# First feed-forward of a two-block kernel: the order of products in its first weight chunk, and of the scalings and low parts of its input

## The chip, the cores and the metric

The kernel runs on one core of one Trainium2 chip. The metric is device time in microseconds (us). The profile is of one execution on that core.

## The reference, cut to what matters

The program computes two transformer-like blocks one after the other on 512 tokens of width 1024. The first block is a state-space mixer beside a sparse attention, then a feed-forward; the second is a pair of recurrent mixers with a modulation computed from a condition vector, then a convolutional feed-forward. The change lies in the first block's feed-forward:

```
x  = x + merged @ w_out
h2 = rmsnorm(x, norm2_g)                            # x * rsqrt(mean(x*x)) * norm2_g
x  = x + square(relu(h2 @ w_up)) @ w_down           # w_up 1024 x 4096, w_down 4096 x 1024
```

In the second block, `mod = silu(c) @ w_mod + b_mod` (and the same for the context's condition) is a product of one row of 1024 with a 1024 x 6144 matrix. It does not depend on the first block, and the kernel computes it during the first feed-forward.

## The kernel before, in words

Activations are kept transposed: features on the 128 partitions in `DT` = 8 slices, the 512 tokens along the free dimension. A matmul multiplies a 128x128 piece of weights with one slice of 128x512 and adds into one PSUM bank; 8 slices make an output tile of 128 features x 512 tokens. In the first feed-forward each fp32 operand is split into a high part, a rounded copy (fp32r), and a low part, the rest. A product is then three matmuls: high weight x high input, high weight x low input, low weight x high input. The function `product` issues these three per slice (its matmul is line 1405).

Weights come in chunks of 1 MB, 128x2048 elements, with 16 pieces: 8 slices for each of two output tiles (m = 0, 1). So a chunk is 2 x 8 x 3 = 48 matmuls. SyncE loads chunks into the two slots of `ring` (line 668). A load may start when the slot's former chunk has been split: ScalarE casts `ring` to `w_hi` (`high`, line 2036), and VectorE subtracts to get `w_lo` (`low`, line 2843), which counts up `split_ready`.

The up projection of the first half, `up1_0`, is 4 rounds of two chunks on TensorE (`wide`, called with name up1_0). Around its first chunk the engines do the following, each in its own program order:

- VectorE finishes the residual sum. ScalarE computes rstd, the inverse root of the mean square (Ln and Exp, lines 1861 and 1862, each with a table load). VectorE then scales slice after slice, h_new = x * norm2_g * rstd (line 2925), and ScalarE casts each to the high part `hT_hi` (line 2115, counting `h_hi_ready`). VectorE subtracts to get `h_lo` (line 2929, counting `h_ready`). In its order, scaling c stands ahead of low part c - 1.
- Chunk 0 of `up1_0` has been split before. Chunk 1 is cast by ScalarE behind the eight casts of h, and split by VectorE behind the eight low parts.
- ScalarE next computes the inverse root for the context (`xc_root`, 128x256, again lines 1861 and 1862), and GpSimd, which waits for it, multiplies the 8 slices of the context with it (line 974). GpSimd then issues the loads of `w_mod` pieces (line 979).
- For each output tile ScalarE takes the ReLU out of PSUM (line 2126) and squares it to the high part of the activation (2128). VectorE squares it too in fp32 (2473, a helper's line) and subtracts to get the low part `act_lo` (2971).
- Ahead of each tile's square VectorE does a part of the modulation, `weigh`: 4 products of a 128x256 piece of `w_mod` with one value per partition, for one of the two conditions, adding up (lines 2954 for the first, 2956). After two such groups TensorE sums over the partitions with four one-column matmuls (`take`, line 1436, trace name rstd for their input, which is a reused place). `take` stands in TensorE's order behind each chunk: behind chunk 0 it waits for `weigh` k = 0 and k = 1, and chunk 1 comes only behind it.

Semaphores alone order the engines against each other; each engine's own order is the program's. Before, `wide` lets TensorE wait for `h_ready` slice by slice in the first tile of chunk 0 of every round. The count is reached in the first round, so the waits have effect only there.

Of the kernel before, what the change touches and what calls it, by code (L numbers as in the profile page):

```python
# [8 lines left out]
ALU = mybir.AluOpType  # L9
# [3 lines left out]
P = 128  # L13
T, C, D = 512, 256, 1024
S = C + T
TT, CT, DT = T // P, C // P, D // P
# [59 lines left out]
T0, C0 = offsets(TILES), offsets(CHUNK_OF)  # L76
BANKS, SLOTS = 4, 2
# [24 lines left out]
BOTH_MODS = 2 * DT // 2  # L102
# [7 lines left out]
SPLIT0 = {name: C0[name] - C0["merge"] for name in ("merge", "out1", "up1_0", "down1_0", "up1_1", "down1_1")}  # L110
# [131 lines left out]
def two_block_program(nc, a, out):  # L242
    ctx = ExitStack()
    with ctx:
# [8 lines left out]
        def sem(name):  # L253
# [25 lines left out]
        xT = sb("xT", [P, DT, T])  # L279
        hT_hi, = parts(hT_hi=(DT, T))  # L280
# [3 lines left out]
        rstd = sb("rstd", [P, T])  # L284
# [5 lines left out]
        act_hi, act_lo, h_lo, w_hi, w_lo = parts(act_hi=(FT // 2, T), act_lo=(FT // 2, T), h_lo=(DT, T),  # L290
                                                 w_hi=(SLOTS, DT * 2 * P), w_lo=(SLOTS, DT * 2 * P))
# [86 lines left out]
        h_new = area(8 * K, DT, T)  # L378
# [75 lines left out]
        acc = banks[:BANKS]  # L454
# [41 lines left out]
        acc_full = sem("acc_full")  # L496
# [5 lines left out]
        rstd_ready, h_ready = sem("rstd_ready"), sem("h_ready")  # L502
# [27 lines left out]
        h_new_ready, h_hi_ready = sem("h_new_ready"), sem("h_hi_ready")  # L530
        hi_ready, split_ready, split_used = sem("hi_ready"), sem("split_ready"), sem("split_used")
# [36 lines left out]
        for h in range(2):  # L568
# [8 lines left out]
            for k in range(2):  # L577
                n = ("re", "im")[(h + k) % 2]
# [17 lines left out]
        def value(part):  # L596

            return part.bitcast(F32)
# [53 lines left out]
        def vcol(name, k=0):  # L652
            return vec[:, VEC[name] + k:VEC[name] + k + 1]
# [432 lines left out]
        def _(pe):  # L1086
# [45 lines left out]
            for c in range(DT + BANKS - 1):  # L1132
                t = T0["x"] + c
                if c < DT:
                    claim(t)
                    for m in range(TT):
                        ins = flip(acc[t % BANKS][:, m * P:(m + 1) * P], x_tok[:, m, c * P:(c + 1) * P])
# [5 lines left out]
                k = c - BANKS + 1  # L1143
# [6 lines left out]
            t = T0["params"]  # L1150
# [3 lines left out]
            for k in range(3):  # L1154
                ins = flip(v[:, VEC1 + 32 * k:VEC1 + 32 * (k + 1)], vrows[0:32, 2 + k, :], 32)
# [19 lines left out]
            for m in range(8):  # L1175
                t = T0["kernel"] + m
# [260 lines left out]
                                        one[:], start=True, stop=True)  # L1437
                ins.then_inc(mod_taken, 1)

            def wide(name, x, rounds, ready=None, mods=None):  # L1440

                n, q, t = C0[name], SPLIT0[name], T0[name]
                with pe.Fori(0, rounds) as i:
                    for c in range(2):
                        pe.wait_ge(split_ready, q + c + 1 + 2 * i)
                        for m in range(2):
                            b = t + 2 * c + m
                            claim(b, i)
                            w = [(k, slice((2 * k + m) * P, (2 * k + m + 1) * P)) for k in range(DT)]
                            product(acc[b % BANKS][:], w, x, n + c, i, m == 0, True, True, ready if c + m == 0 else None)\  # L1450
                                .then_inc(acc_full, 1)
                        if mods:
                            take(*mods[:1], c, mods[1], i)
# [12 lines left out]
            def looped(name, src, rounds):  # L1466
                with pe.Fori(0, rounds) as i:
                    for k in range(2):
                        linear(T0[name] + 2 * k, C0[name] + k, src, i=i, tile_rounds=1, slot_rounds=1)

            for h in range(2):
                wide(f"up1_{h}", (hT_hi, h_lo), 4, (h_ready, DT), (6 * h, BOTH_MODS * (1 + h)))
                n, q, t = C0[f"down1_{h}"], SPLIT0[f"down1_{h}"], T0[f"down1_{h}"]
                pe.wait_ge(act_ready, 2 + (h + 1) * FT // 2)
                with pe.Fori(0, 2) as i:
                    for c in range(4):
                        pe.wait_ge(split_ready, q + c + 1 + 4 * i)
                        for m in range(2):
                            b = t + c // 2 * 2 + m
                            if c % 2 == 0:  # L1480
                                claim(b, i)
                            w = [(k + c % 2 * DT, slice((2 * k + m) * P, (2 * k + m + 1) * P)) for k in range(DT)]
                            ins = product(acc[b % BANKS][:], w, (act_hi, act_lo), n + c, i, m == 0, c % 2 == 0, c % 2 == 1)
                            if c % 2:
                                ins.then_inc(acc_full, 1)
                        if c % 2:
                            take(6 * h + 4, c // 2, 4 * h, i)
# [981 lines left out]
        def _(ve):  # L2469
            step = Steps(ve, dve_step)  # L2470

            def product(out, x, y):
                return ve.tensor_tensor(out, x, y, ALU.mult)  # L2473
# [446 lines left out]
            add_square(DT - 1, DT + 6)  # L2920
            residual_done("out1")
            ve.wait_ge(rstd_ready, 2)
            for c in range(DT + 1):
                if c < DT:
                    ve.scalar_tensor_tensor(h_new[:, c, :], xT[:, c, :], vcol("norm2_g", c), rstd[:], ALU.mult, ALU.mult)\
                      .then_inc(h_new_ready, 1)
                if c:
                    ve.wait_ge(h_hi_ready, c)
                    ve.tensor_tensor(h_lo[:, c - 1, :], h_new[:, c - 1, :], value(hT_hi[:, c - 1, :]), ALU.subtract)\  # L2929
                      .then_inc(h_ready, 1)  # L2930
            low(C0["up1_0"] + 1, SPLIT0["up1_0"] + 1)
            free(ve, act_ready, 2)
            free(ve, mod_taken)
# [459 lines left out]
```

## Time and profile before

| what | us |
|---|---|
| median of 3 runs (lowest, highest) | 1928.28 (1926.69, 1928.95) |
| the profiled execution, its own time | 1929.19 |
| its span, first to last instruction | 1927.4 |
| TensorE matmul busy | 1816.8 (94%) |
| VectorE busy | 1128.8 (59%) |
| ScalarE busy | 695.2 (36%) |
| GpSimd busy | 457.8 (24%) |
| ring loads of w_up, 512 KB each: median from issue to landing | 4.7 |
| mean granted TensorE clock, share of full speed | 0.971 |

Positions are microseconds from the start of the span. The engines are named PE (TensorE matmul), PEld (TensorE weight load), DVE (VectorE), ACT (ScalarE), POOL (GpSimd) and SPq (SyncE's issue of DMAs). L1405 is line 1405 of the kernel. Several buffers share one large tile called arena in the names. `bank` is a PSUM bank. PEclk 1.00 is 2.4 GHz and 0.50 is 1.2 GHz.

### The profile page before, as it was taken

The numbers are of one execution on the slowest core, as the hardware profiler recorded it, in microseconds if no ns is written. First come the engines' busy times: TensorE is split into PE (matmuls) and PEld (weight loads), VectorE is DVE, ScalarE is ACT, GpSimd is POOL, SyncE is SP. The second block draws the span as 40 slices with busy tenths as digits, with TensorE's granted clock in tenths as the row PEclk, the third lists the DMA queues.
The fourth block names the chain that finished last, engine by engine and source line by source line (L and its number), as shares of the span: only waits on it lengthen the run. The fifth ranks groups of instructions, "written<-read, shape, count | busy, mean of one in ns | idle before, by whom it ended". The sixth has DMA issues, their size and how long they took to land.

```text
span 1927.4 us, 20620 instructions
## 1 busy us (share of the span) xinstructions
PE 1816.8 (94%) x7237; PEld 1244.3 (65%) x7237; DVE 1128.8 (59%) x2140; ACT 695.2 (36%) x1132; POOL 457.8 (24%) x443
## 2 busy tenths in 40 slices
PE   6998898999988999999999989999999799999996
PEld 3546633378776878887845455656566388888885
DVE  5959543244447755675524055666673487777776
ACT  3253555333344321332242143535361433333234
POOL 2732100030012100010000113131320165556552
PEclk9998799999998999999999999999999899999999
DMA  4264200043333544554303212121110324332411
GB/s 124 87 123 110 77 0 1 17 133 88 111 110 120 177 140 141 164 174 147 115 2 88 55 33 55 40 48 45 44 44 23 98 68 130 100 98 73 124 44 44
DMA packets 184811, 164.42 MB, mean 85 GB/s; under 512 B 17559, under 2 KB 168787, under 8 KB 184715
## 3 DMA queue, kind: packets, MB, share of 16 engines
q1 hardware_dynamic: 172363, 123.99, 22.0%
q0 software_dynamic: 11808, 39.29, 7.0%
q8 instruction: 45, 0.74, 0.2%
q14 instruction: 35, 0.29, 0.1%
q10 hardware_dynamic: 560, 0.12, 0.0%
HBM read 153.73 MB, written 4.21 MB: 82 GB/s over the span
## 4 chain that ended last, share of the span: by engine, by line
PE 74%; DVE 13%; issue 5%; ACT 3%; DMA 2%; POOL 1%; SPq 1%; POOLq 0%; DVEq 0%; ACTq 0%
PE bank L1405 27%; PE bank L1751 18%; PE bank L1513 9%; PE bank L1527 4%; DVE arena L2473 2%; PE bank L1345 2%; PE bank L1359 2%; PE bank L1632 2%; PE bank L1301 1%; DMA arena<-arena 1%; PE bank L1640 1%; PE bank L1591 1%; PE bank L1554 1%; SPq L686 1%; DVE arena L3203 1%
## 5 line engine op out<-in xcount | busy, mean ns | idle before, releaser
L3339 DVE SCALAR_TENSOR_TENSOR arena<-bank,ffn_taps,arena 128x441 f32<-128x441 f32 (+2 forms) x352 | 220.1, 686 | 87.0 <-ACT arena L2433 87.0
L1513 PE MATMUL bank<-hT,ring 128*128 128x512 f32 x448 | 198.4, 597 | 0.0
L2843 DVE TENSOR_TENSOR w_lo<-ring,w_hi 128x2048 fp32r<-128x2048 f32 x52 | 119.2, 2291 | 124.8 <-ACT w_hi L2036 120.7
L1405 PE MATMUL bank<-h_lo,w_hi 128*128 128x512 f32 x448 | 177.8, 397 | 3.0 <-DVE w_lo L2843 1.7
L2036 ACT CAST w_hi<-ring 128x2048 fp32r<-128x2048 f32 x52 | 98.8, 1900 | 187.1 <-PE bank L1405 187.1
L1405 PE MATMUL bank<-hT_hi,w_hi 128*128 128x512 f32 x384 | 156.2, 407 | 4.8 <-DVE h_lo L2929 4.8
L1513 PEld LDWEIGHTS bank<-hT,ring 128*128 128x128 f32 x448 | 84.4, 192 | 98.1 <-issue 97.8
L1056 POOL TENSOR_TENSOR w_lo<-ring,w_hi 128x2048 fp32r<-128x2048 f32 x22 | 104.6, 4756 | 177.2 <-ACT w_hi L2407 121.9
L1405 PE MATMUL bank<-act_hi,w_hi 128*128 128x512 f32 x352 | 139.2, 395 | 4.7 <-DVE act_lo L2971 4.7
L1751 PE MATMUL bank<-hT_hi,w_hi 128*128 128x512 f32 x336 | 133.2, 396 | 0.0
L1405 PE MATMUL bank<-act_lo,w_hi 128*128 128x512 f32 x352 | 133.0, 393 | 0.0
L1751 PE MATMUL bank<-hT_hi,w_lo 128*128 128x512 f32 x336 | 133.0, 396 | 0.0
L1751 PE MATMUL bank<-h_lo,w_hi 128*128 128x512 f32 x336 | 132.4, 394 | 0.0
L979 POOL DMA_DIRECT2D arena<-in_w_mod x48 | 36.0, 750 | 301.7 <-DVE rstd L2956 298.2
L2956 DVE SCALAR_TENSOR_TENSOR rstd<-arena,silu_c,rstd 128x256 f32<-128x256 f32 x224 | 103.2, 490 | 4.3
L1405 PE MATMUL bank<-hT_hi,w_lo 128*128 128x512 f32 x256 | 103.4, 404 | 0.0
L1405 PE MATMUL bank<-act_hi,w_lo 128*128 128x512 f32 x256 | 100.8, 394 | 0.0
L1405 PEld LDWEIGHTS bank<-h_lo,w_hi 128*128 128x128 f32 x448 | 85.5, 191 | 22.7 <-issue 3.5
L1405 PEld LDWEIGHTS bank<-hT_hi,w_hi 128*128 128x128 f32 x384 | 73.3, 191 | 23.2 <-issue 4.9
L1405 PEld LDWEIGHTS bank<-act_hi,w_hi 128*128 128x128 f32 x352 | 66.8, 190 | 18.6 <-issue 4.9
L2433 ACT ACTIVATE arena<-bank,ffn_taps 128x512 f32<-128x512 f32 x44 | 30.0, 685 | 127.4 <-PE bank L1751 120.7
L1405 PEld LDWEIGHTS bank<-act_lo,w_hi 128*128 128x128 f32 x352 | 66.9, 190 | 13.9
(488 smaller groups left out, 3623.0 us busy)
## 6 DMA issues: line engine op xcount, KB each, us to landing
ring<-in_w_up SPq DMA_DIRECT2D x76, 512.0 KB, 4.7
arena<-in_w_mod POOLq DMA_DIRECT2D x48, 512.0 KB, 4.3
ring<-in_w_in SPq DMA_DIRECT2D x72, 256.0 KB, 3.2
ring<-in_w_down SPq DMA_DIRECT2D x32, 512.0 KB, 4.0
ring<-in_w_in SPq DMA_DIRECT2D x30, 512.0 KB, 4.2
arena<-in_w_down SPq DMA_DIRECT2D x22, 512.0 KB, 4.2
ring<-in_w_out SPq DMA_DIRECT2D x8, 512.0 KB, 3.9
ring<-in_w_out SPq DMA_DIRECT2D x16, 256.0 KB, 3.0
```

What stands on the lines that cost most here:

```text
L1056: pool.tensor_tensor(w_lo[:, j % 2, :], ring[:, j % 2, :], value(w_hi[:, j % 2, :]), ALU.subtract)\
L1345: ins = pe.matmul(o[:, 0:T - b * P], kk[:, m, g, b * P:(b + 1) * P], q_ext[g][:, h % HPG, b * P:], start=True, stop=True)
L1359: ins = pe.matmul(o[:, b * P:], v_tok[:, m, b, g * HD:(g + 1) * HD], probT[:, s % 4, 0:T - b * P], start=False, stop=j == PARTS - 1)
L1405: ins = pe.matmul(out, u[:, n % SLOTS, cols], v[:, k, :], start=start and k == w[0][0] and m == 0, stop=stop and k == w[-1][0] and m == 2)
L1513: ins = pe.matmul(o, w[:, k, :], src[:, k, 0:n], start=k == 0, stop=k == DT - 1)
L1527: ins = pe.matmul(o[:], src, w, start=k == 0, stop=k == DT - 1)
L1632: ins = pe.matmul(o[:, d * (P + 1):(d + 1) * (P + 1)], weight(d, s, b), ml_v[:, s, i, :], start=s == srcs[0], stop=s == srcs[-1])
L1751: ins = pe.matmul(out, u[:, at:at + P], v[:, k, :], start=n == 0 and m == 0, stop=n == len(tiles) - 1 and m == 2)
L2036: sc.copy(w_hi[:, n % SLOTS, :], ring[:, n % SLOTS, :]).then_inc(hi_ready, 1)
L2843: ve.tensor_tensor(w_lo[:, n % SLOTS, :], ring[:, n % SLOTS, :], value(w_hi[:, n % SLOTS, :]), ALU.subtract)\
L2956: ins = ve.scalar_tensor_tensor(total, w, by, total, ALU.mult, ALU.add)
L3339: return ve.scalar_tensor_tensor(o[:, ys, xs], x[:, yt, xt], ffn_taps[:, at:at + 1], o[:, ys, xs], ALU.mult, ALU.add)
```

## The change

On TensorE, chunk 0 of the first round leaves the loop and becomes `wide_first`. It first issues the products with the high part of h for both tiles: per slice the high and the low weight, tile 0 with a wait for the slice's cast (`h_hi_ready`), then tile 1. Behind them come the products with the low part of h, 8 for tile 0 with a wait for `h_ready` per slice, then 8 for tile 1. The two tiles' banks are open at the same time. Chunk 1 of the first round follows with its two `take`s in a loop of one pass, and `wide` does the rounds from 1 on. No number of products changes. On VectorE the eight scalings come first, and the eight low parts behind them; then the split of chunk 1 as before. The waits for `h_ready` are gone from `wide`, in the second half (up1_1) too.

```
-            def wide(name, x, rounds, ready=None, mods=None):
+            def wide(name, x, rounds, ready=None, mods=None, first=0):
                 n, q, t = C0[name], SPLIT0[name], T0[name]
-                with pe.Fori(0, rounds) as i:
+                with pe.Fori(first, rounds) as i:
...
+            def wide_first(name, mods):
+                n, q, t = C0[name], SPLIT0[name], T0[name]
+                pe.wait_ge(split_ready, q + 1)
+                for m in range(2):
+                    claim(t + m)
+                    for k in range(DT):
+                        if m == 0:
+                            pe.wait_ge(h_hi_ready, k + 1)
+                        for u in (w_hi, w_lo):
+                            ins = pe.matmul(acc[(t + m) % BANKS][:], u[:, n % SLOTS, (2 * k + m) * P:(2 * k + m + 1) * P],
+                                            hT_hi[:, k, :], start=k == 0 and u is w_hi, stop=False)
+                            if m + k == 0 and u is w_hi:
+                                ins.then_inc(split_used, 1)
+                for m in range(2):
+                    for k in range(DT):
+                        if m == 0:
+                            pe.wait_ge(h_ready, DT + k + 1)
+                        ins = pe.matmul(acc[(t + m) % BANKS][:], w_hi[:, n % SLOTS, (2 * k + m) * P:(2 * k + m + 1) * P],
+                                        h_lo[:, k, :], start=False, stop=k == DT - 1)
+                    ins.then_inc(acc_full, 1)
+                with pe.Fori(0, 1) as i:
+                    take(*mods[:1], 0, mods[1], i)
+                    pe.wait_ge(split_ready, q + 2)
+                    for m in range(2):
+                        b = t + 2 + m
+                        claim(b)
+                        w = [(k, slice((2 * k + m) * P, (2 * k + m + 1) * P)) for k in range(DT)]
+                        product(acc[b % BANKS][:], w, (hT_hi, h_lo), n + 1, i, m == 0, True, True).then_inc(acc_full, 1)
+                    take(*mods[:1], 1, mods[1], i)
+
             for h in range(2):
-                wide(f"up1_{h}", (hT_hi, h_lo), 4, (h_ready, DT), (6 * h, BOTH_MODS * (1 + h)))
+                mods = 6 * h, BOTH_MODS * (1 + h)
+                if h == 0:
+                    wide_first("up1_0", mods)
+                wide(f"up1_{h}", (hT_hi, h_lo), 4, None, mods, 1 - h)
...
             ve.wait_ge(rstd_ready, 2)
-            for c in range(DT + 1):
-                if c < DT:
-                    ve.scalar_tensor_tensor(h_new[:, c, :], xT[:, c, :], vcol("norm2_g", c), rstd[:], ALU.mult, ALU.mult)\
-                      .then_inc(h_new_ready, 1)
-                if c:
-                    ve.wait_ge(h_hi_ready, c)
-                    ve.tensor_tensor(h_lo[:, c - 1, :], h_new[:, c - 1, :], value(hT_hi[:, c - 1, :]), ALU.subtract)\
-                      .then_inc(h_ready, 1)
+            for c in range(DT):
+                ve.scalar_tensor_tensor(h_new[:, c, :], xT[:, c, :], vcol("norm2_g", c), rstd[:], ALU.mult, ALU.mult)\
+                  .then_inc(h_new_ready, 1)
+            for c in range(DT):
+                ve.wait_ge(h_hi_ready, c + 1)
+                ve.tensor_tensor(h_lo[:, c, :], h_new[:, c, :], value(hT_hi[:, c, :]), ALU.subtract).then_inc(h_ready, 1)
             low(C0["up1_0"] + 1, SPLIT0["up1_0"] + 1)
```

## Rows read from the trace of the kernel before

**Rows 1.** The page: engines (busy, share of span) and the chain by engine.

```profile
PE 1816.8 (94%) x7237; PEld 1244.3 (65%) x7237; DVE 1128.8 (59%) x2140; ACT 695.2 (36%) x1132; POOL 457.8 (24%) x443
...
PE 74%; DVE 13%; issue 5%; ACT 3%; DMA 2%; POOL 1%; SPq 1%; POOLq 0%; DVEq 0%; ACTq 0%
```

**Rows 2.** The chain of waits in order of time: start us, us, what.

```profile
587.51 1.81 ACT w_hi L2036
...
601.00 13.74 PE bank L1405 x48
...
615.08 11.31 PE bank L1405 x48
626.39 0.34 PE bank L1436 x4
626.73 11.31 PE bank L1405 x48
```

**Rows 3.** Timeline, TensorE: start, us, operation, count, idle before and its releaser.

```profile
580.02 0.77 PE L1405 MATMUL bank<-hT_hi,w_hi 128*128 128x512 f32 x1 [4.54 <-DVE h_lo L2929]
...
594.46 0.39 PE L1405 MATMUL bank<-hT_hi,w_lo 128*128 128x512 f32 x1
600.00 1.00 PE L1436 MATMUL bank<-one,rstd 128*128 128x1 f32 x4 [5.15 <-DVE rstd L2956]
```

**Rows 4.** Timeline, VectorE.

```profile
527.04 4.90 DVE L2882 TENSOR_TENSOR act_hi<-arena,h_lo 128x512 fp32r<-128x512 f32 x8 [0.68 <-ACT h_lo L2096]
...
577.74 1.42 DVE L2925 SCALAR_TENSOR_TENSOR arena<-xT,vec,rstd 128x512 f32<-128x512 f32 x2 [3.94 <-ACT rstd L1862]
...
587.54 0.69 DVE L2929 TENSOR_TENSOR h_lo<-arena,hT_hi 128x512 fp32r<-128x512 f32 x1
589.35 2.29 DVE L2843 TENSOR_TENSOR w_lo<-ring,w_hi 128x2048 fp32r<-128x2048 f32 x1 [1.12 <-ACT w_hi L2036]
...
592.22 1.88 DVE L2956 SCALAR_TENSOR_TENSOR rstd<-arena,silu_c,rstd 128x256 f32<-128x256 f32 x3
...
596.30 3.54 DVE L2956 SCALAR_TENSOR_TENSOR rstd<-arena,silu_c,rstd 128x256 f32<-128x256 f32 x4
...
611.43 2.04 DVE L2956 SCALAR_TENSOR_TENSOR rstd<-arena,silu_c,rstd 128x256 f32<-128x256 f32 x4
```

**Rows 5.** Timeline, ScalarE.

```profile
578.53 1.28 ACT L2115 CAST hT_hi<-arena 128x512 fp32r<-128x512 f32 x2 [0.82 <-DVE arena L2925]
...
586.89 0.62 ACT L2115 CAST hT_hi<-arena 128x512 fp32r<-128x512 f32 x1 [0.64 <-DVE arena L2925]
587.41 1.90 ACT L2036 CAST w_hi<-ring 128x2048 fp32r<-128x2048 f32 x1
```

**Rows 6.** Stretches: us, PE busy (matmuls recorded), PEclk, DMA share, GB/s.

```profile
579.32:585.80 6.48, 5.78 (x14) 0.50 0.00 0
...
600.00:606.13 6.13, 6.13 (x17) 0.50 0.60 191
```

**Rows 7.** Timeline, SyncE's issues of ring loads.

```profile
555.76 0.93 SPq L668 DMA_DIRECT2D ring<-in_w_up  x2
```

**Rows 8.** GpSimd: timeline, then durations of line 974 (ns min/median/max).

```profile
592.92 7.51 POOL L974 TENSOR_TENSOR arena<-arena,sq 128x256 f32<-128x256 f32 x8 [50.39 <-ACT sq L1862]
...
L974 POOL TENSOR_TENSOR arena<-arena,sq x8: 897/906/1175, 592.9 to 599.5; 128x256 f32<-128x256 f32 x8
```

**Rows 9.** Groups by line, VectorE, 592.9 to 600, then 610 to 616.

```profile
L2473 DVE TENSOR_TENSOR root<-arena 128x512 f32<-128x512 f32 x2 | 2.4, 1217 | 0.0
L2971 DVE TENSOR_TENSOR act_lo<-root,act_hi 128x512 f32 x1 | 0.9, 859 | 0.3 <-DVE root L2473 0.3
...
L2473 DVE TENSOR_TENSOR root<-arena 128x512 f32<-128x512 f32 x2 | 1.4, 692 | 5.1 <-ACT arena L2126 5.1
```

**Rows 10.** The chain in order of time, at the down projection.

```profile
687.34 23.67 PE bank L1405 x96
...
711.79 21.92 PE bank L1405 x96
```

## The prediction

> **What bounds the kernel now.** The engine table comes first: TensorE is busy for 94% of the span and carries 74% of the chain that ended last [rows 1]. So a change counts if it lets TensorE begin or resume earlier. The chain of waits in order of time, read over the stretch that the diff touches (577 to 627 us), shows who holds it there [rows 2]. From 577.74 to 587 us the chain lies on VectorE, which alternates a scaling of h (line 2925) with a low part of h (2929). It then crosses to ScalarE's cast of the last high part (2115) and of the next weight chunk (w_hi, 2036), comes back to VectorE at 589.35 (w_lo, 2843), runs there through the modulation products (2954/2956), the square of the first ReLU tile (2473) and its low part (2971), and reaches TensorE only at 600.00 [rows 3], with the four small products of `take` (line 1436). Behind them chunk 1 begins.
>
> The reader should see what is not on that chain. TensorE did the 48 products of chunk 0 from 580.02 to 594.85 and then stood 5.15 us [rows 3]. What released it was VectorE's second group of modulation products (`weigh` with k = 1), not a weight or an activation. The diff speeds up chunk 0, but whatever is won inside chunk 0 only lengthens this wait. The change is worth what it moves on the path of VectorE.
>
> **TensorE's chunk 0.** Before, the first product waits for the low part of slice 0 and starts at 580.02. After, it waits for the cast alone. The first scaling starts at 577.74 as now, the first cast at 578.53 and takes 0.62 us [rows 4, 5], so TensorE starts near 579.3, 0.7 us earlier. The granted clock is 0.50, the 1.2 GHz level, from the start up to 585.8 [rows 6]; I take full clock from there on, as the products keep coming. At half clock 512 columns take 0.427 us a product; at full clock a chunk's 48 products take 11.31 us, 0.235 each [rows 2]. Two products for each high slice take 0.86 us at half clock against a slice every 0.68 us (two scalings of 0.74 us end after 1.42 [rows 4]), so TensorE is not starved. About 15 products are done by 585.8, the other 33 take 7.7 us, and chunk 0 ends near 593.5, some 1.3 us before 594.85. Tile 0 is complete with product 40, near 591.6, not near 589.1 as now (half of the 48 products, with the wait for its low parts). All low parts are there by 588.0 (below), ahead of the high products' end (near 589.8), so the low products wait for nothing. This saves nothing by itself: `take` waits for VectorE.
>
> **VectorE.** It has the same instructions in another order. Eight scalings in a row take 6 x 0.68 + 1.42 = 5.50 us, from 577.74 to 583.24. Eight low parts of the same shape in a row took 4.90 us in an earlier step (line 2882, [rows 4]); issued just ahead of the last scaling's end, they run to about 588.05. Now the last one ends at 588.23. The alternating order thus hardly wasted VectorE's time, and this part is worth 0.2 us at most.
>
> **ScalarE.** Here is the gain. Its eight casts keep up with the scalings (0.62 us each against 0.68). The last one starts near 583.26 and not at 586.89, 3.63 us earlier. The cast of w_hi follows in ScalarE's order, today 0.52 us after the last cast's start [rows 5]: 583.8 to 585.7. Its data have long landed: the ring load of this chunk is issued at 555.76, when the slot's former weights are split, and the profile's page gives a median of 4.7 us to landing for loads of this kind [rows 7]. So w_lo on VectorE no longer waits for w_hi (1.12 us of idle today [rows 4]) and starts behind the last low part, at 588.03 instead of 589.35: 1.32 us earlier. This is the first term. The end of w_lo also lets SyncE issue the ring load of chunk 3, earlier by the same; no one on the path waits for it.
>
> **What the earlier ScalarE triggers.** Behind w_hi it computes the context's inverse root, and that releases GpSimd's eight multiplications (line 974): at 592.92 now, 6.03 us behind the last cast's start. After, near 589.28. They take 7.51 us [rows 8], to 596.8. While they run, VectorE's operations are stretched: four products of line 2956 take 3.54 us against 2.04 alone [rows 4], line 2473 has 1217 ns against 692, line 2971 has 859 [rows 9] against the same 0.69 that such an operation takes alone (587.54 [rows 4]). Today the overlap costs VectorE up to 599.85: three products of the first `weigh` 1.88 against 1.53 (three quarters of 2.04), that is 0.35; the square 0.53; the low part 0.17; the second `weigh` 1.50 [rows 4, 9]. Sum 2.55 us.
>
> After, the overlap lies earlier. (1) w_lo: 1.25 us of its 2.29 run alone, the other 1.04 beside GpSimd. No row shows w_lo in overlap. The bounds are no stretch (0) and a doubling (+1.04), just over the highest factor here; I take 1.76, that of line 2473, a tensor-tensor operation too: +0.79. (2) Three products of the first `weigh`, all stretched at 0.37 each: +1.12. (3) Square and low part as now, +0.70. (4) The second `weigh` starts at 596.54 with 0.25 us of overlap left: +0.11. Sum 2.72, so 0.17 more than now. GpSimd's end is uncertain too: its slowest took 1175 ns against a median of 906 [rows 8]; eight of those last to 598.7 and put another 1.4 us on the second `weigh`. That is the lower bound of the gain.
>
> The Trainium skill, page "GPSIMD Engine Reference", section "8. Key points", says that GpSimd shares its SBUF interfaces with VectorE and contends with VectorE instructions that have two SBUF inputs. w_lo reads the ring and w_hi, both in SBUF, so by the skill it would be stretched, and the sum stays near -1.15; were w_lo untouched, the sum would be near -1.6. This speaks against part of the gain, and the stretched rows of two-input operations agree with it.
>
> **Edits at nothing.** The per-slice waits that `wide` loses in its later rounds: chunks with and without them take 11.31 us each (615.08 and 626.73, [rows 2]). The separate loop entries on TensorE: `take` between two rounds leaves 0.34 us now, and at the new entries TensorE waits for VectorE anyway (chunk 1) or has a queue before it; if uncovered, one costs tenths of a microsecond (the trace shows no fresh entry of this kind; the nearest is that 0.34). The square needs the ReLU of tile 0: tile full at 591.6, ReLU 0.6 us, ready at 592.3, wanted at 594.26. Slack 2 us.
>
> **Sum.** 1.32 - 0.17 = 1.15 us: `take` near 598.85 instead of 600.00. From there TensorE is the chain (13.74 us for chunk 1, then 11.31 + 0.34 again and again [rows 2]), and everything behind is relative to it. The profiled execution took 1929.19 us (span 1927.4) and would take 1928.04; it lies 0.91 above the median of 1928.28, so the prediction on the median is 1927.1. Bounds of this case alone: a gain of 1.6 (w_lo unstretched) down to -0.2 (GpSimd to 598.7): 1926.7 to 1928.5.
>
> **Rivals.** (A) *The restart finds the full clock sooner.* Chunk 1 runs at 0.50 for 6.13 us now [rows 6], which costs 13.74 - 11.31 = 2.4 us. A restart at 687.34 cost 23.67 - 21.92 = 1.75 us against the group behind it [rows 10]. For it: the restart moves, and these two restarts of dense work paid differently. Against: the wait in front stays about 5 us (593.5 to 598.85). Time: 0.7 us less, 1926.4; if later restarts also fall well, 1925.5.
>
> (B) *The gain is eaten.* GpSimd's operations run longer beside w_lo and take the second `weigh` with them, or a later restart pays up to 1.75 us more for its clock. For: all of the first 1.32 us is VectorE time that moves into the overlap. Against: the overlap does not grow, as GpSimd has the same eight operations. Time 1928.4.
>
> (C) *Slower: tile 0 is finished too late.* The new order completes it with the 40th product instead of the 24th. If half clock held through all 40 (17.1 us at 0.427), it would be full at 596.4, its ReLU done at 597.1, and the square, then the second `weigh`, would start 2.9 us late, less 0.8 of overlap that is over by then: `take` at 600.95, 0.95 us later than now, 1929.2. It decides from a tile full later than 593.6. For it: 2.5 us are added to tile 0 by construction. Against: half clock ended after 5.8 and 6.1 us of work in both stretches here.
>
> (D) *The change saves what it seems to save,* chunk 0's 1.4 us, because `take` is not the limit. It gives 1926.9, as good as the forecast, and only the trace tells them apart. Against it stands the 5.15 us wait. It goes with the forecast.
>
> **How the numbers follow.** Forecast with D 0.50 (1926.6 to 1928.0), A 0.22, B 0.20, C 0.08. The range is 1925.2 to 1929.5: low end from A with a later restart, high end just beyond C. 0.2%, 3.9 us, is about what a measurement of this kernel can tell from no change, and none of the cases reaches it. I leave 0.07 for faster (several restarts that fall well) and 0.04 for slower (C with a bad restart behind it). Same: 0.89.
>
> **What would show it.** Right: scalings end near 583.2, low parts in a row to 588.0, w_hi near 583.8, w_lo at 588.0 with no idle before it, GpSimd's line 974 near 589.3, w_lo over 2.9 us long, `take` near 598.9, and TensorE's idle ahead of it still over 5 us. Wrong: w_lo starts later than 588.5; w_lo keeps 2.29 us beside GpSimd; the square waits for ScalarE; or the small products start later than 599.7. All positions are relative to the first scaling, as earlier stages may shift a little.

## The result: about 5.5 us faster, outside the range

| | median of the runs, us | ratio to the kernel before, 95% interval |
|---|---|---|
| kernel before | 1928.57 (19 runs) | |
| changed kernel | 1923.03 (19 runs, 1921.30 to 1929.68) | 0.9974 (0.9965 to 0.9982) |
| changed kernel, second set | 1921.72 (5 runs) | 0.9966 (0.9952 to 0.9979) |

One of the 19 runs of the kernel before took 3138.27 us; the ratios compare fast runs alone. By the medians the gain is 5.5 us, by the ratio 5.0 (3.5 to 6.7). The forecast was 1927.1, the range 1925.2 to 1929.5. The move had the right sign and between four and five times the size of the 1.15 us that were forecast.

The profiled execution of the changed kernel took 1929.51 us, at the upper end of its own runs. Its first scaling of h begins at 582.03 and not at 577.74: it lost 4.3 us on the way there, ahead of everything that the diff touches. Part of that is a stretch at half clock that the kernel before does not have there (PEclk 1.00 from 392.20 to 400.00); the rest is open:

```profile
395.70:399.00 3.30, 3.30 (x9) 0.50 1.16 297
```

So positions below are often given behind the first scaling of h, as the program ahead of it is the same. Counted from there to the end of the span, the two profiles are 4.99 us apart (1349.66 before, 1344.67 after), about as much as the times.

The page of the changed kernel, its span and its engines; TensorE has the same 7237 matmuls:

```profile
span 1926.7 us, 20604 instructions
...
PE 1814.7 (94%) x7237; PEld 1242.1 (64%) x7237; DVE 1126.9 (58%) x2140; ACT 695.4 (36%) x1132; POOL 458.1 (24%) x443
```

The chain of waits of the changed kernel in order of time (start us, us, what):

```profile
582.03 5.39 DVE arena L2958 x8
587.42 2.55 DVE h_lo L2962 x5
...
590.35 1.89 DVE h_lo L2962 x3
592.23 2.20 DVE w_lo L2877
...
602.90 1.02 PE bank L1436 x4
603.91 12.88 PE bank L1405 x48
...
617.13 11.31 PE bank L1405 x48
...
689.40 23.59 PE bank L1405 x96
```

Against [rows 2], ScalarE's cast of w_hi has left the chain: it goes from scalings over low parts to w_lo on VectorE alone. The small products of `take` start 20.87 us behind the first scaling, where it was 22.26: 1.39 us earlier. Then a thing that the sum did not have: chunk 1 itself takes 12.88 us instead of 13.74.

VectorE of the changed kernel, timeline; it answers to [rows 4]:

```profile
582.03 5.39 DVE L2958 SCALAR_TENSOR_TENSOR arena<-xT,vec,rstd 128x512 f32<-128x512 f32 x8 [3.93 <-ACT rstd L1896]
587.33 4.90 DVE L2962 TENSOR_TENSOR h_lo<-arena,hT_hi 128x512 fp32r<-128x512 f32 x8
592.15 2.28 DVE L2877 TENSOR_TENSOR w_lo<-ring,w_hi 128x2048 fp32r<-128x2048 f32 x1
...
594.62 0.56 DVE L2986 TENSOR_SCALAR rstd<-arena,silu_c 128x256 f32<-128x256 f32 x1 [0.17 <-DVE tick L650]
595.22 2.58 DVE L2988 SCALAR_TENSOR_TENSOR rstd<-arena,silu_c,rstd 128x256 f32<-128x256 f32 x3
597.73 1.21 DVE L2507 TENSOR_TENSOR root<-arena 128x512 f32<-128x512 f32 x1
599.20 0.87 DVE L3003 TENSOR_TENSOR act_lo<-root,act_hi 128x512 f32 x1 [0.27 <-DVE root L2507]
599.99 2.85 DVE L2988 SCALAR_TENSOR_TENSOR rstd<-arena,silu_c,rstd 128x256 f32<-128x256 f32 x4
```

w_lo has no idle time before it any more (1.12 us in [rows 4]). ScalarE and GpSimd of the changed kernel, timeline, answering to [rows 5, 8]:

```profile
582.81 5.26 ACT L2149 CAST hT_hi<-arena 128x512 fp32r<-128x512 f32 x8 [0.82 <-DVE arena L2958]
587.98 1.90 ACT L2070 CAST w_hi<-ring 128x2048 fp32r<-128x2048 f32 x1
...
593.48 8.04 POOL L974 TENSOR_TENSOR arena<-arena,sq 128x256 f32<-128x256 f32 x8 [46.67 <-ACT sq L1896]
```

The first of the eight, which begins while w_lo runs, takes 1.55 us; in [rows 8] none took over 1.18:

```profile
593.48 1.55 POOL L974 TENSOR_TENSOR arena<-arena,sq 128x256 f32<-128x256 f32 x1 [46.67 <-ACT sq L1896]
```

TensorE of the changed kernel, timeline, answering to [rows 3]:

```profile
583.57 0.76 PE L1481 MATMUL bank<-hT_hi,w_hi 128*128 128x512 f32 x1 [3.81 <-ACT hT_hi L2149]
...
592.59 3.81 PE L1489 MATMUL bank<-h_lo,w_hi 128*128 128x512 f32 x16
602.90 1.02 PE L1436 MATMUL bank<-one,rstd 128*128 128x1 f32 x4 [6.50 <-DVE rstd L2988]
...
878.05 0.49 PE L1405 MATMUL bank<-act_hi,w_hi 128*128 128x512 f32 x1 [2.37 <-DVE act_lo L3003]
```

TensorE is done with chunk 0 early (at 596.40, 14.37 us behind the first scaling; 17.11 before) and idles 6.50 us in front of `take`, not 5.15. The last line is the first product of the second down projection, and it is quick. The stretches (busy, PEclk, DMA share, GB/s) show why. In the changed kernel:

```profile
603.90:607.20 3.30, 3.30 (x9) 0.50 0.73 242
...
878.10:881.50 3.40, 3.40 (x15) 1.00 0.03 10
...
1470.00:1474.00 4.00, 4.00 (x39) 1.00 0.01 4
```

In the kernel before, the same places:

```profile
876.30:879.30 3.00, 3.00 (x7) 0.50 0.01 5
1469.90:1473.20 3.30, 3.30 (x18) 0.50 0.02 5
```

And its second down projection's first product, TensorE, timeline:

```profile
876.25 0.79 PE L1405 MATMUL bank<-act_hi,w_hi 128*128 128x512 f32 x1 [2.37 <-DVE act_lo L2971]
```

The pause in front of the second down projection is 2.37 us in both kernels. Behind it, TensorE runs at half clock (1.2 GHz) in one and at full clock in the other: the pause is the same, its place in time is not. Hence the account of this pair of profiles: 1.39 us for `take`; 0.86 for chunk 1 (half clock lasted to 6.1 us behind the start of `take` or a little longer before [rows 6], and to 4.4 us behind it now); 0.08 for the first down group (23.67 and 23.59); 1.43 for the group at the second down projection (23.46 in the chain before, 22.03 after). That is 3.76 of the 3.92 us by which the second block's first long group of products (64 of them, 27.66 us, at 997.99 before, 998.36 after) lies nearer to the first scaling. The other 1.07 us of this pair lie in the second block, where the kernel before has the half-clock stretch at 1469.90 and the changed one has none. That these 1.07 us belong to the change is not shown: the profile of peel_only below, which is no faster than the kernel before, lacks that stretch too.

### The profile page after: what moved, and what is told of

Same layout as the page of the kernel before. It is cut to its first block, busy times and chain, and to the rows that moved or that the text cites. A ratio compares the mean times of both kernels' runs of the same rounds, so it can differ in the third digit from the quotient of the medians.

```text
span 1926.7 us, 20604 instructions
## 1 busy us (share of the span) xinstructions
PE 1814.7 (94%) x7237; PEld 1242.1 (64%) x7237; DVE 1126.9 (58%) x2140; ACT 695.4 (36%) x1132; POOL 458.1 (24%) x443
## 4 chain that ended last, share of the span: by engine, by line
PE 80%; DVE 9%; issue 5%; ACT 3%; SPq 1%; DMA 1%; POOL 1%; POOLq 0%; DVEq 0%; ACTq 0%
PE bank L1405 27%; PE bank L1785 18%; PE bank L1547 9%; PE bank L1561 4%; PE bank L1123 3%; PE bank L1345 2%; PE bank L1359 2%; PE bank L1666 2%; PE bank L1674 2%; PE bank L1199 1%; PE bank L1301 1%; PE bank L1625 1%; SPq L686 1%; PE bank L1588 1%; PE bank L1100 1%
## 5 line engine op out<-in xcount | busy, mean ns | idle before, releaser
L1405 PE MATMUL bank<-h_lo,w_hi 128*128 128x512 f32 x432 | 170.8, 395 | 3.0 <-DVE w_lo L2877 1.7
L1405 PE MATMUL bank<-hT_hi,w_hi 128*128 128x512 f32 x368 | 148.5, 404 | 0.0
L1785 PE MATMUL bank<-hT_hi,w_hi 128*128 128x512 f32 x336 | 133.2, 396 | 0.4 <-POOL w_lo L1056 0.4
L1785 PE MATMUL bank<-hT_hi,w_lo 128*128 128x512 f32 x336 | 133.0, 396 | 0.0
L1785 PE MATMUL bank<-h_lo,w_hi 128*128 128x512 f32 x336 | 132.4, 394 | 0.0
L1405 PE MATMUL bank<-hT_hi,w_lo 128*128 128x512 f32 x240 | 95.7, 399 | 0.0
L1405 PE MATMUL bank<-h_lo,w_lo 128*128 128x512 f32 x192 | 75.9, 396 | 0.0
```

The source lines that it names most:

```text
L1405: ins = pe.matmul(out, u[:, n % SLOTS, cols], v[:, k, :], start=start and k == w[0][0] and m == 0, stop=stop and k == w[-1][0] and m == 2)
L1785: ins = pe.matmul(out, u[:, at:at + P], v[:, k, :], start=n == 0 and m == 0, stop=n == len(tiles) - 1 and m == 2)
```

## Experiments

All landmarks are from one profiled execution each, behind its own first scaling; the last column is the ratio to the kernel before, timed on the same chip.

| kernel | `take` | chunk 1 | down group 1 | down group at the 2nd half | long group of block 2 at | ratio (95%) |
|---|---|---|---|---|---|---|
| before | 22.26 | 13.74 | 23.67 | 23.46 | 420.25 | |
| changed | 20.87 | 12.88 | 23.59 | 22.03 | 416.33 | 0.9974 (0.9965, 0.9982) |
| after_again | 20.86 | 12.92 | 23.60 | 22.06 | 416.52 | 0.9966 (0.9952, 0.9979) |
| peel_only | 22.16 | 13.91 | 23.71 | 23.64 | 420.35 | 0.9995 (0.9986, 1.0004) |
| pe_only | 22.21 | 13.80 | 23.68 | 23.53 | 420.27 | 1.0003 (0.9993, 1.0012) |
| ve_only | 21.04 | 11.30 | 22.06 | 22.06 | 413.20 | 0.9968 (0.9956, 0.9980) |
| hi_late | 22.69 | 13.57 | 23.67 | 23.45 | 420.44 | 1.0007 (0.9996, 1.0019) |
| after_delay | 22.30 | 13.69 | 23.66 | 23.62 | 420.20 | 0.9996 (0.9987, 1.0005) |
| delay_one | 21.51 | 14.08 | 23.69 | 23.67 | 420.01 | 0.9984 (0.9975, 0.9993) |
| before_warm | 22.24 | 11.28 | 22.05 | 22.05 | 414.29 | 0.9967 (0.9956, 0.9979) |
| after_warm | 20.95 | 11.31 | 22.06 | 22.05 | 413.04 | 0.9958 (0.9943, 0.9973) |
| take_late | 20.96 | | 22.09 | 23.48 | 413.44 | 0.9958 (0.9945, 0.9971) |
| pool_late | 18.09 | 12.64 | 22.04 | 22.07 | 412.98 | 0.9969 (0.9957, 0.9981) |
| pool_warm | 18.09 | 11.31 | 22.05 | 22.07 | 412.64 | 0.9957 (0.9944, 0.9971) |

**after_again: the same kernel.** No edit.

> The changed kernel itself once more, for a second profile and a second set of times. Path theory: relative to the first scaling of h, the four small products of take start 20.9 us later (22.3 before), and the time is 1.2 to 2 us below the kernel before plus what clock restarts give. Layout theory (new TensorE code shifts something far behind): the gain of 4 to 6 us appears mostly behind 700 us. Clock theory: the gain is spread over the restarts of TensorE behind its idle times and differs between this profile and the first by 1 us or more at the same restart.

The two profiles of the changed kernel agree within 0.04 us at each restart, though their first scalings are 1.39 us apart (582.03 and 580.64). So what the clock does at these restarts repeats; my expectation that it would differ by 1 us or more was wrong. The gain is real, and in both profiles the larger part of it lies ahead of the second block.

**peel_only and pe_only: TensorE's half of the change.** The edit of peel_only keeps the new code of TensorE, but with the old order and waits, and VectorE as before:

```
+                for m in range(2):
+                    claim(t + m)
+                    w = [(k, slice((2 * k + m) * P, (2 * k + m + 1) * P)) for k in range(DT)]
+                    product(acc[(t + m) % BANKS][:], w, (hT_hi, h_lo), n, 0, m == 0, True, True,
+                            (h_ready, DT) if m == 0 else None).then_inc(acc_full, 1)
```

> Only the TensorE code of the first chunk is taken out of the loop, with the old order of products, the old waits for the low parts, and VectorE as before. Path theory: same time as before, within 0.5 us (ratio 0.9997 to 1.0003). Layout theory: 3 us or more faster (ratio 0.9985 or less).

pe_only is the changed kernel with that part of the diff taken back which orders VectorE's scalings and low parts.

> TensorE as in the change (high products of both tiles first), VectorE as before (scaling and low part in turn). Path theory: chunk 0 ends earlier but take still starts 22.3 us behind the first scaling; time as before within 0.5 us. Layout theory: 3 us or more faster. Clock theory: the idle time in front of take grows from 5.15 to about 6.5 us; the restart costs between 1.7 and 2.5 us, so up to 0.8 us either way.

Both take the time of the kernel before. TensorE and VectorE of pe_only, timeline:

```profile
596.85 1.01 PE L1436 MATMUL bank<-one,rstd 128*128 128x1 f32 x4 [4.29 <-DVE rstd L2990]
```

```profile
586.25 2.29 DVE L2877 TENSOR_TENSOR w_lo<-ring,w_hi 128x2048 fp32r<-128x2048 f32 x1 [1.11 <-ACT w_hi L2070]
```

The new order of products alone moves nothing: w_lo still waits 1.11 us for w_hi. I had expected TensorE to idle 6.5 us in front of `take`; it is 4.29. With VectorE's old order a scaling, and so a cast, comes only every 1.26 us, and TensorE, which now wants nothing but the casts, stops for each of the last four. One of these stops, TensorE, timeline:

```profile
580.67 0.50 PE L1481 MATMUL bank<-hT_hi,w_hi 128*128 128x512 f32 x1 [0.53 <-ACT hT_hi L2149]
```

So chunk 0 ends 17.92 us behind the first scaling, later than the 17.11 of the kernel before. It cost nothing, as `take` waits for VectorE. New code on TensorE gives no gain that the runs can tell from none (peel_only, expected at 0.9985 or less if code that moved were the cause), so that theory falls.

**ve_only: VectorE's half alone.** The kernel before with the two loops of the change in VectorE (the lines of the diff from `for c in range(DT + 1)` on).

> VectorE as in the change (eight scalings, then eight low parts), TensorE as before, so its first product waits for low part 0, some 6.1 us behind the first scaling. Path theory: w_hi is cast 3.6 us earlier as in the change, take starts 20.9 us behind the first scaling, at least 1.3 us faster than before. Clock theory: chunk 0 ends near 20 us behind the first scaling, TensorE idles only 1 us in front of take and keeps full clock, so 2 us more: 3 to 4 us faster than before. Layout theory: as before, since TensorE's code is the old one.

It has all of the gain, 6 us by the ratio, where I had expected 3 to 4. Its profile even keeps full clock through chunk 1. TensorE, timeline, and a stretch:

```profile
598.62 0.60 PE L1436 MATMUL bank<-one,rstd 128*128 128x1 f32 x4 [0.91 <-DVE rstd L2954]
```

```profile
599.30:610.40 11.10, 11.10 (x50) 1.00 0.67 223
```

With the old order of products TensorE starts chunk 0 later and pauses only 0.91 us before `take`. Its profile is 3.1 us ahead of the changed kernel's at block 2 (413.20 and 416.33), but in the times it has no advantage over the whole change (1922.83 against 1921.72 in the same set of runs): TensorE's half is worth nothing measurable here, to either side.

**hi_late: is it ScalarE's early cast?**

```
+            sc.wait_ge(h_ready, 2 * DT)
             high(C0["up1_0"] + 1, SPLIT0["up1_0"] + 1, free=True)
```

> The changed kernel, but ScalarE casts the weights of chunk 1 only after the eighth low part of h is done. TensorE and VectorE keep the order of the change. If the first term (the earlier cast lets w_lo follow the low parts at once) is the source, w_lo starts 2.0 us later, take 22.9 us behind the first scaling, and the gain is gone: ratio 0.9990 to 1.0010. If the order of VectorE itself were the source, the gain of 5 to 6 us would stay.

ScalarE, then VectorE of hi_late, timeline:

```profile
585.50 1.91 ACT L2070 CAST w_hi<-ring 128x2048 fp32r<-128x2048 f32 x1 [4.19 <-DVE h_lo L2963]
```

```profile
587.44 2.29 DVE L2878 TENSOR_TENSOR w_lo<-ring,w_hi 128x2048 fp32r<-128x2048 f32 x1 [1.97 <-ACT w_hi L2070]
```

VectorE's order is the new one, and the gain is gone. The source is the cast that comes early enough for w_lo to follow the low parts at once.

**after_delay and delay_one: put `take` back.** The changed kernel with two idle additions (one in delay_one) behind the split of chunk 1:

```
             low(C0["up1_0"] + 1, SPLIT0["up1_0"] + 1)
+            for c in range(2):
+                step(ve.tensor_tensor(relu2[:, c, :], h_new[:, 1, :], h_new[:, 2, :], ALU.add))
```

> The changed kernel with two idle additions of 128x512 on VectorE behind the split of chunk 1, some 1.3 to 1.5 us, so that take starts 22.2 to 22.4 us behind the first scaling, as in the kernel before. Everything else of the change stays. Theory 1 (the whole gain hangs on when take starts, the part over 1.3 us coming from TensorE's clock at the restarts behind it): the chunk-1 restart again costs 13.7 to 13.9 us and the time is that of the kernel before, ratio 0.9990 to 1.0005. Theory 2 (the gain over 1.3 us has another source in the new order): 4 us below the kernel before remain, ratio 0.9980.

> The changed kernel with one idle addition on VectorE behind the split of chunk 1 instead of two: take 21.5 us behind the first scaling, 0.65 us later than in the change and 0.75 earlier than before. If time follows take in proportion, half of the gain is left: 2.5 to 3 us below the kernel before, ratio 0.9985. If the gain over 1.3 us is a step of the clock, it is still whole here, since the take lies still ahead of the place where the half clock of the change and of the kernel before part (21.9 us behind the first scaling): 4.5 to 5.5 us below, ratio 0.9970 to 0.9977.

The chain of after_delay, then of delay_one:

```profile
598.37 1.02 PE bank L1436 x4
599.39 13.69 PE bank L1405 x48
```

```profile
596.85 1.01 PE bank L1436 x4
597.86 14.08 PE bank L1405 x48
```

A delay of 1.43 us on VectorE takes back the whole gain, as far as the interval can tell (0.9987 to 1.0005): with `take` at 22.30 all restarts cost what they cost before. So the gain hangs on when `take` starts. delay_one went against the theory of a step of the clock at 21.9: in its profile `take` at 21.51 already has the costly restarts, chunk 1 even the dearest of all (14.08). Among the profiles with this pause unfilled and the change's order, the costly restarts set in between 20.87 and 21.51. The time keeps 3 us of the gain (0.9984), which is the number that the other theory, time in proportion to `take`, had given. Its profile does not bear that theory out: the long group of block 2 is only 0.24 us nearer than before, and another 1.86 us lie behind it. Whether other executions of delay_one have cheaper restarts is open.

**before_warm and after_warm: the clock's part by itself.** Overwritten matmuls fill TensorE's pauses, 26 of them ahead of the first `take` in after_warm (20 in before_warm), 9 ahead of each down projection. before_warm also has its first chunk out of the loop, as peel_only has. The edit of after_warm:

```
+            def warm(bank, w, x, count):
+                for _ in range(count):
+                    pe.matmul(acc[bank % BANKS][:], w, x, start=True, stop=True)
...
+                claim(t + 2)
+                warm(t + 2, hT_hi[:, 1, 0:P], hT_hi[:, 0, :], 26)
                 with pe.Fori(0, 1) as i:
                     take(*mods[:1], 0, mods[1], i)
...
+                claim(t, 0)
+                warm(t, hT_hi[:, 1, 0:P], hT_hi[:, 0, :], 9)
                 pe.wait_ge(act_ready, 2 + (h + 1) * FT // 2)
```

> The kernel before in its work (first chunk out of the loop, old order of products, old VectorE order) with 20 additional matmuls, their results overwritten, on TensorE in front of the first take, and 9 in front of the wait for the activations of each of the two down projections, to fill the idle times. Clock theory: the restarts run at full clock (chunk 1 in 11.3, first down groups in 21.9 us) and the time falls by 5 to 6 us, ratio 0.9970. Theory of a fixed cost elsewhere: same as before.

> The changed kernel with 26 such matmuls in front of the first take and 9 in front of each down projection. With the clock's part taken out of both, it lies below before_warm by the path alone, 1.3 us (0.7 to 2), if theory 1 holds; by 4 us or more if the new order brings something else. Against the kernel before: ratio 0.9955 to 0.9965.

The chain of before_warm, then of after_warm:

```profile
599.32 11.28 PE bank L1405 x48
```

```profile
596.90 11.31 PE bank L1405 x48
...
680.80 22.06 PE bank L1405 x96
...
868.05 22.05 PE bank L1405 x96
```

Nothing of the work is changed in before_warm, only pauses are filled, and it is as fast as the change (0.9967). Of its profile, the long group of block 2 comes 5.96 us earlier than before: 2.46 + 1.62 + 1.41 for the three restarts, 0.47 elsewhere. With the clock out of the way in both, the change moves that group by 414.29 - 413.04 = 1.25 us: that is the path, and it is near the 1.15 of the forecast. In the times the two are 0.9967 and 0.9958, 1.7 us apart with wide intervals. The pair of profiles ends 6.3 us apart, because before_warm's has three half-clock stretches in the recurrent mixers, which after_warm's has not:

```profile
1189.20:1192.50 3.30, 3.30 (x18) 0.50 0.00 0
1380.40:1383.70 3.30, 3.22 (x15) 0.50 0.00 0
1465.70:1469.00 3.30, 3.30 (x17) 0.50 0.00 0
```

**take_late.** The first `take` goes behind the first tile of chunk 1, the second stays behind its second tile:

```
                 with pe.Fori(0, 1) as i:
-                    take(*mods[:1], 0, mods[1], i)
...
-                    take(*mods[:1], 1, mods[1], i)
+                        take(*mods[:1], m, mods[1], i)
```

> The changed kernel with the first take put behind the first tile of chunk 1 instead of in front of it, and the second behind its second tile. Chunk 1 then waits for its split alone (12.4 us behind the first scaling), so TensorE goes from chunk 0 to chunk 1 without the 6.5 us of idle and at full clock. Expected: chunk 1 starts 14.4 us behind the first scaling instead of 21.9 and takes 11.7 us: 8 us below the changed kernel, ratio 0.993 to 0.994, if nothing on VectorE becomes late; if the modulation products then hold TensorE at a later take, part of it is given back there, ratio 0.995 to 0.997.

The ratio of 0.9958 is not the 0.993 to 0.994 that I had expected, and its interval overlaps that of the change. TensorE, timeline:

```profile
605.28 0.61 PE L1436 MATMUL bank<-one,rstd 128*128 128x1 f32 x4 [2.77 <-DVE rstd L2987]
```

VectorE is the bound there: from w_lo of chunk 1 to the end of the second `take`'s products, at 605.2, its timeline has no idle time longer than 0.3 us, and so the second `take` waits 2.77 us. The part given back is the one that I had named (0.995 to 0.997). And the restart at the second down projection costs 23.48 us again, with the first `take` at 20.96: that landmark alone does not fix what later restarts cost.

**pool_late and pool_warm.** GpSimd multiplies the context two weight loads later:

```
-                if n == 1:
+                if n == 3:
                     pool.wait_ge(rstd_ready, 3)
```

> The changed kernel with GpSimd's eight multiplications of the context put two weight loads later in its program. They then no longer lie beside the first modulation products, whose overlap costs 2.8 us in the profile of the change. Expected: take 18.1 us behind the first scaling, 2.8 earlier; TensorE's idle ahead of it 3.8 instead of 6.5 us. By the path alone 2.8 us below the change, ratio 0.9955; the clock may add or take up to 2 us; nothing is gained if the load or the ReLU then holds VectorE.

> pool_late with the idle times filled: 15 overwritten matmuls in front of the first take, 9 in front of each down projection. By path 2.8 us below after_warm, which stands 8 to 10 us below the kernel before: ratio 0.9935 to 0.9945.

VectorE of pool_late, then its GpSimd, timeline:

```profile
588.47 1.53 DVE L2988 SCALAR_TENSOR_TENSOR rstd<-arena,silu_c,rstd 128x256 f32<-128x256 f32 x3
...
591.48 2.04 DVE L2988 SCALAR_TENSOR_TENSOR rstd<-arena,silu_c,rstd 128x256 f32<-128x256 f32 x4
```

```profile
606.84 9.01 POOL L974 TENSOR_TENSOR arena<-arena,sq 128x256 f32<-128x256 f32 x8
```

Here a w_lo lies beside GpSimd from its start to its end. It takes 2.39 us, hardly more than alone; but one of GpSimd's operations takes 2.79. VectorE, timeline, then the durations of line 974 (ns min/median/max):

```profile
610.35 2.39 DVE L2877 TENSOR_TENSOR w_lo<-ring,w_hi 128x2048 fp32r<-128x2048 f32 x1 [0.35 <-ACT w_hi L2070]
```

```profile
L974 POOL TENSOR_TENSOR arena<-arena,sq x8: 737/920/2788, 606.8 to 614.9; 128x256 f32<-128x256 f32 x8
```

Without GpSimd beside them the products have their undisturbed times, and `take` starts at 18.09, as worked out. In the profile it is 3.35 us earlier at block 2; the times show no gain over the change (0.9969, where 0.9955 was expected by the path). GpSimd's operations now lie beside the `weigh` of the next round, whose `take` then waits 1.11 us. pool_warm missed its expectation as well: 0.9957 and not 0.9935 to 0.9945. Its first `take` is 2.86 us earlier than that of after_warm, but its long group of block 2 only 0.40 us (412.64 and 413.04). The best ratios are those of pool_warm (0.9957), after_warm and take_late (0.9958). Each is faster than the kernel before, but the interval of each overlaps that of the change, and the runs can't rank the three.

## Why the prediction was wrong

- **What bounds the stretch: held.** The order of TensorE's products, most of the diff, is worth nothing by itself (pe_only). The change is worth what it moves on VectorE.
- **First term, w_lo at 588.03 for 589.35 (1.32 us): held, a little low.** It starts 10.12 us behind the first scaling instead of 11.61, 1.49 earlier. Scalings take 5.39 and not 5.50. hi_late, where the cast is late and w_lo and `take` with it, shows that ScalarE's earlier cast is what the gain needs.
- **TensorE's chunk 0: its half clock was taken over from the kernel before, and missed.** The prediction has half clock up to 585.8 and the end of chunk 0 15.8 us behind the first scaling. It was full clock 4.8 us behind it (586.8) and chunk 0 ended at 14.4; the pause in front of `take` was 6.50 us, not 5.35. It cost nothing there. But it was the first sign that the clock at a restart is no constant.
- **Second term, the overlap with GpSimd (0.17 us more): the sum held, the parts did not.** Before it cost 2.55; now 0.21 + 1.05 + 0.52 + 0.18 + 0.81 = 2.77. The 0.21 is the first product of `weigh` (0.56 us, 0.35 alone), for which the prediction had no term. But w_lo, which I stretched by 0.79 us, kept 2.28 us with GpSimd running beside its last 0.95, which the prediction had named as a sign of being wrong; the second `weigh`, given 0.11, paid 0.81, since GpSimd worked 8.04 us and not 7.51. The Trainium skill's rule ("GPSIMD Engine Reference", "8. Key points") would have it contend as an instruction with two SBUF inputs. For lines 2988, 2507 and 3003 the trace agrees with it (2.85 us in the overlap against 2.04 without in pool_late). At w_lo the trace agrees too, but there it is GpSimd that pays: its operation beside w_lo took 1.55 us in the change and 2.79 in pool_late, against 0.74 for the shortest, while w_lo kept 2.28 and took 2.39. In both cases w_lo had begun first. The prediction put this cost on VectorE at once; it came by way of GpSimd's later end, in the second `weigh`.
- **The sum at `take`: held.** 1.15 forecast, 1.39 in the profile, 1.25 in the warm pair.
- **The step that failed: "From there TensorE is the chain ... and everything behind is relative to it".** That took the restarts behind `take` as fixed costs. They are not: the chunk-1 restart gave 0.86 us more, and the one at the second down projection 1.43; another 1.07 lie in the second block in this pair of profiles. after_delay shows that the gain in time follows the start of `take`, path and restarts together; before_warm shows that what goes beyond the path is the clock.
- **Rival A had this mechanism, with the wrong size and chance.** Its 0.7 us is the difference of two restarts; I priced one and let the others be luck. From the first scaling to the second block the kernel before has five half-clock stretches (at 579, 599, 688, 876 and 971). I read the clock of the first two and the price of the third. In the changed kernel the first lasts 3.4 us and not 6.8, the second ends sooner behind `take`, and the fourth is gone. Its chance was 0.22, since I took the outcome for luck. The profiles repeat it to 0.04 us.
- **Rival B (gain eaten) came in part and was made up for.** GpSimd did run longer and the second `weigh` paid for it, 0.81 us, but w_lo itself paid nothing of its 0.79.
- **Rivals C (tile 0 late) and D (`take` is not the limit) did not come.** The square waits for nothing: TensorE has left half clock at 586.8 and finishes tile 0 in time. And `take` is the limit, as its pause grew.
- **The chances.** 0.07 for a gain over 0.2% was too low by a wide margin; 5.5 us is 0.29%, and by the ratio it is 0.26% (0.18 to 0.35).

What stays open: what decides whether a restart is followed by half clock, and which of the second block's restarts are. The profiles show between none and three there that others lack, worth 1 to 5 us, but one execution each can't tell how often each falls.

## What to carry to other kernels

When a change moves a restart of TensorE, list every pause behind it and the granted clock that follows each: a pause of 2.4 us cost 1.4 us more or nothing here, by where it fell, and the same shift can be worth several times itself. Filling such pauses with overwritten products tells the clock's part from the path's, and may be the cheaper gain: before_warm reached it without the change. And where two engines pass data back and forth slice by slice, ask what is queued behind the last slice on the other engine; here the path gain came from one cast standing behind eight.

## What the runs showed of the hardware that was not expected

- The same pause of 2.37 us before the same product left half clock behind it in one kernel (876.30: 0.50) and full clock in the other (878.10: 1.00).
- What the clock does at a restart repeats between executions whose earlier parts differ by 1.4 us (12.88 and 12.92, 23.59 and 23.60, 22.03 and 22.06 us).
- A delay of 0.65 us on VectorE (delay_one) cost chunk 1 another 1.2 us: 14.08 against 12.88.
- Where VectorE's subtraction of 128x2048 had begun first, GpSimd paid for the overlap: the subtraction took 2.39 us with GpSimd beside it throughout (2.28 alone), and the GpSimd operation that began 0.2 us behind it took 2.79 us and not 0.74 (pool_late). Products of 128x256 (line 2988) went from 0.48 us each to 0.83 in the median beside the same work.
